# Group 0 of a hybrid decoder layer: four weight blocks cast and multiplied by halves of their rows, and the first row tiles normalised in another order

## The chip, the cores and the metric

The kernel runs on all 8 cores of one Trainium2 chip. Each core works on its own part of the batch with the same program, and nothing passes between cores. The metric is the device time of the slowest core in microseconds (us), as the median over runs; less is better. TensorE (PE) multiplies matrices into PSUM, VectorE (DVE) and ScalarE (ACT) do elementwise work and empty PSUM, GpSimd (POOL) does small elementwise work and issues the transfers that cast fp32 weights to bf16, and SyncE (SP) issues the other transfers.

## The reference

One layer of a hybrid trunk, for 8 prompts of 2048 tokens (one for each core, behind 16 meta tokens) and 128 sample tokens (16 for each core):

```python
h = RMSNorm(x) * g_mix
u, q, f, v, og, ga, gb = split(h @ w_in)          # 512 columns each, ga and gb 1024
ya = (pool_mix(u) @ w_pool * pool_scale) @ w_a    # trailing means over 2, 4, 8, 16 tokens, minus the token
fg = lb + (1 - lb) * sigmoid(f);  k = 1 - fg;  q = silu(q)
S_t = diag(fg_t) S_{t-1} + k_t outer v_t;  o_t = S_t^T q_t     # 4 heads of 128 x 128
yb = (RMSNorm(o) * g_onorm * silu(og)) @ w_b
x  = x + (sigmoid(ga) * ya + sigmoid(gb) * yb) @ w_out
x  = x + relu(RMSNorm(x) @ w_up)^2 @ w_down;  y = RMSNorm(x)
```

## The kernel before

A core's 2048 prompt tokens are worked through as four groups of 512, and then the MLP runs over the same four groups. Group 0 also carries 32 rows more, the 16 sample rows and the 16 meta rows (tile -1 in the code), so its transposed activations `hT[0]` have 544 columns: 32, and then four row tiles of 128 (tiles 0 to 3).

The weights of `w_in` are nine blocks of 1024 rows by 512 columns (`f, v, u, q, og, gb0, ga0, ga1, gb1`), each held in SBUF as `wblk[slot]`, 8 row slices (k = 0 to 7) of 128 x 512. A block is fetched and cast by one transfer from POOL's queue. Block `f` is issued as soon as row tile 0 has landed, `v` behind the norm of the first tiles, and the others from the list `more` at fixed places of the planner.

**The start.** `rms1` sums a tile's squares on ACT, takes the power -1/2 on POOL (an add at L644 and a pow at L576) and scales the tile (on DVE, L651, for tiles 0, 1, -1 and 2; on ACT for tile 3). Its second part turns the tile with 8 transposes on PE (L621), and DVE multiplies the result by `gmix` into `hT[0]` (L576; called an eviction below). Between them stand 13 matmuls on constants (`warm`, L1246), whose result nobody reads.

**The projections.** `f`, `u` and `q` are made transposed, one head at a time: `fm` (L595) runs 8 row slices x 2 column chunks of 272 for a head, 16 matmuls into two PSUM banks, and ACT empties the pair. `v` and `og` are made row tile by row tile: `tm` (L607), 8 matmuls of 512 columns into one bank. Every block has one dependency: its first matmul waits until the whole block has landed, and `fm` waits for all five row tiles.

**The order.** There is no scheduler at run time. Each engine runs its instructions in the order in which the Python code adds them; a planner `Timeline` counts units (one for each head or tile) and adds side work when its due time in units has come. For group 0 the order of units is f (4 heads), v (tiles -1 to 3), u (4), q (4), og (5 tiles). Behind f stand the decay factors of the four heads, at times counted from the end of f (`b0`): `prep_ln` on ACT (Ln, one for each head), `prep_scan` on DVE (a scan at L676, a copy, a subtraction), `prep_exp` on ACT (two Exp), `prep_k` on DVE (L696). They are due at 0 (Ln of all heads, scans of heads 0 and 1), 2 (Exp of head 0, scan of head 2), 4 (Exp of head 1, scan of head 3), 6 and 7. `meta_1` (due 9; 4 transposes, L725) needs all four `prep_k`; `meta_2` (due 10.1; 4 matmuls, L734) follows. `prep_q` on DVE multiplies q by the decay, 1.5 units behind each head's eviction, and the pooling sums of u run on DVE too. The first tile of the recurrence (`r_tile(0, 0)`, part `a`: transposes at L752 and score matmuls at L762, which stand between `og` of tile 0 and of tile 1) reads all four heads of `qt`, so it waits for the last `prep_q`. `sample_pool` (L861 and L849) is a stretch of small fp32 matmuls further on in group 0.

## Time and profile before

| | us |
|---|---|
| time, median of 3 runs | 899.56 (899.15 to 900.22) |
| time of the profiled execution | 899.98 |
| its span, slowest core (core 0) | 898.4 |
| spans of the 8 cores | 894.7 to 898.4 |
| PE busy, core 0 | 866.9 (96%) |
| DVE, ACT, POOL busy | 418.2, 354.4, 122.1 |

The span is the time from the first to the last instruction of a core; the profiled execution's time is 1.6 us above it. PE is busy nearly throughout, so the time is the sum of PE's instructions and of the short stretches in which it waits.

### The profile page before, as it was taken

The numbers are of one execution on the slowest core, as the hardware profiler recorded it, in microseconds if no ns is written. First come the engines' busy times: TensorE is split into PE (matmuls) and PEld (weight loads), VectorE is DVE, ScalarE is ACT, GpSimd is POOL, SyncE is SP. The second block draws the span as 40 slices with busy tenths as digits, with TensorE's granted clock in tenths as the row PEclk, the third lists the DMA queues.
The fourth block names the chain that finished last, engine by engine and source line by source line (L and its number), as shares of the span: only waits on it lengthen the run. The fifth ranks groups of instructions, "written<-read, shape, count | busy, mean of one in ns | idle before, by whom it ended". The sixth has DMA issues, their size and how long they took to land.

```text
span 898.4 us, 14902 instructions; the slowest of 8 cores (894.7 to 898.4 us)
## 1 busy us (share of the span) xinstructions
PE 866.9 (96%) x4864; PEld 449.6 (50%) x4945; DVE 418.2 (47%) x695; ACT 354.4 (39%) x625; POOL 122.1 (14%) x190
## 2 busy tenths in 40 slices
PE   4999999999999999999999999999999999999996
PEld 2667654444444444465444444444444444688443
DVE  4574565777487676754544114441144412234122
ACT  3654536564465627541333313332233312233222
POOL 4113320244004511243000000000000000000000
PEclk9999999999999999999999999999999999999999
DMA  9999952448414768978999042200420011200121
GB/s 173 163 169 197 185 144 102 124 120 192 165 47 136 177 192 177 171 106 121 217 204 181 7 137 80 63 1 24 117 94 0 1 47 48 74 1 1 34 67 67
DMA packets 91463, 97.24 MB, mean 108 GB/s; under 512 B 37725, under 2 KB 72157, under 8 KB 91372
## 3 DMA queue, kind: packets, MB, share of 16 engines
q1 hardware_dynamic: 67404, 65.88, 25.7%
q0 software_dynamic: 23984, 30.41, 23.9%
q8 instruction: 41, 0.67, 0.3%
q14 instruction: 34, 0.28, 0.1%
HBM read 92.35 MB, written 26.11 MB: 132 GB/s over the span
## 4 chain that ended last, share of the span: by engine, by line
PE 86%; DVE 4%; issue 4%; ACT 4%; DMA 1%; POOL 0%; DVEq 0%; ACTq 0%; SPq 0%; POOLq 0%
PE ps L595 48%; PE ps L1357 24%; PE ps L607 8%; ACT arena L573 3%; PE ps L1054 2%; DVE arena L576 1%; DVE arena L676 1%; DVE arena L696 1%; DMA arena<-xp 1%; PE ps L621 1%; PE ps L1246 1%; PE ps L906 0%; PE ps L762 0%; PE ps L779 0%; PE ps L1355 0%
## 5 line engine op out<-in xcount | busy, mean ns | idle before, releaser
L595 PE MATMUL ps<-arena 128*128 128x512 bf16 (+2 forms) x2675 | 489.8, 338 | 7.0 <-ACT arena L573 2.4
L595 PEld LDWEIGHTS ps<-arena 128*128 128x128 bf16 x2720 | 261.0, 98 | 211.9 <-issue 16.0
L573 ACT ACTIVATE arena<-ps 128x512 f32<-128x512 f32 (+7 forms) x318 | 185.8, 597 | 293.7 <-PE ps L595 205.9
L573 ACT ACTIVATE arena<-arena 128x1024 bf16<-128x1024 f32 (+6 forms) x234 | 152.2, 666 | 243.4 <-DVE arena L1371 167.6
L1357 PE MATMUL ps<-arena 128*128 128x512 bf16 x1003 | 220.6, 379 | 1.2 <-issue 0.2
L576 DVE TENSOR_TENSOR arena<-arena 128x512 bf16<-128x512 f32 (+6 forms) x214 | 146.4, 691 | 134.7 <-ACT arena L573 125.6
L1357 PEld LDWEIGHTS ps<-arena 128*128 128x128 bf16 x1024 | 100.0, 98 | 121.4 <-issue 1.3
L576 DVE TENSOR_TENSOR arena<-ps,arena 128x512 f32<-128x512 f32 (+4 forms) x153 | 105.9, 708 | 74.2 <-PE ps L595 17.4
L607 PE MATMUL ps<-arena 128*128 128x512 bf16 (+2 forms) x469 | 106.6, 379 | 0.9 <-issue 0.3
L1371 DVE SCALAR_TENSOR_TENSOR arena<-ps,arena 128x1024 f32<-128x1024 f32 (+2 forms) x18 | 22.0, 1222 | 152.5 <-PE ps L1357 138.2
L576 POOL TENSOR_TENSOR arena<-arena 128x512 f32<-128x512 bf16 (+7 forms) x78 | 77.8, 1004 | 74.7 <-DMA arena<-sth 23.6
L607 PEld LDWEIGHTS ps<-arena 128*128 128x128 bf16 (+2 forms) x480 | 45.9, 97 | 56.3 <-issue 1.7
L1380 DVE SCALAR_TENSOR_TENSOR arena<-arena 128x1024 f32<-128x1024 f32 (+2 forms) x18 | 22.0, 1224 | 34.4 <-ACT arena L573 34.4
L676 DVE TENSOR_TENSOR_SCAN arena<-arena 128x512 f32<-128x512 bf16 (+1 forms) x16 | 19.6, 1228 | 22.1 <-ACT arena L573 22.1
L888 DVE TENSOR_SCALAR arena<-arena 128x512 bf16<-128x512 bf16 (+2 forms) x56 | 19.0, 340 | 2.8
L690 POOL COPY arena<-arena 128x4 f32<-128x4 f32 x16 | 6.8, 422 | 94.4 <-ACT arena L573 94.4
L621 PE MATMUL ps<-arena 128*128 128x128 bf16 (+1 forms) x56 | 5.7, 265 | 12.6 <-DVE arena L651 12.6
L576 DVE TENSOR_TENSOR ps<-ps,arena 128x512 f32<-128x512 f32 x16 | 11.1, 694 | 9.6 <-PE ps L906 9.6
L1054 PE MATMUL ps<-arena 128*128 128x512 bf16 x63 | 14.2, 379 | 0.1
L766 DVE CAST_PREDICATED arena<-arena,ps 128x512 bf16<-128x512 uint32 x16 | 11.0, 686 | 6.2 <-PE ps L763 6.0
L573 ACT ACT_TABLE_LOAD x9 | 11.5, 1283 | 1.5 <-PE ps L595 1.3
L696 DVE SCALAR_TENSOR_TENSOR arena<-arena 128x512 bf16<-128x512 f32 (+1 forms) x16 | 11.7, 751 | 0.8 <-ACT arena L573 0.8
(97 smaller groups left out, 237.1 us busy)
## 6 DMA issues: line engine op xcount, KB each, us to landing
arena<-xp SPq DMA_DIRECT2D x32, 512.0 KB, 6.7
arena<-w_in POOLq DMA_DIRECT2D x9, 1024.0 KB, 20.5
x1d<-arena SPq DMA_DIRECT2D x16, 512.0 KB, 5.2
arena<-w_up POOLq DMA_DIRECT2D x8, 1024.0 KB, 12.7
arena<-x1d SPq DMA_DIRECT2D x16, 512.0 KB, 4.6
y_p<-arena SPq DMA_DIRECT2D x15, 512.0 KB, 2.9
arena<-w_down POOLq DMA_DIRECT2D x5, 1024.0 KB, 25.5
h2d<-arena SPq DMA_DIRECT2D x16, 256.0 KB, 4.6
```

Source lines behind the costliest of these rows:

```text
L573: P.add("act", lambda h: h.activation(out=out, in_=in_, func=func, **kw), reads=reads, writes=writes)
L576: P.add(eng, lambda h: h.tensor_tensor(out=out, in0=a, in1=b, op=op), reads=reads, writes=writes)
L595: i = h.matmul(ps[:, bb, 0:m], lhsT=wfn(k), rhs=rfn(k, c, m), start=(k == 0), stop=(k == K - 1))
L607: i = h.matmul(ps[0:rows, b, :], lhsT=lfn(k), rhs=rfn(k), start=(k == 0), stop=(k == K - 1))
L621: i = h.transpose(out=o[:, k, 0:rows], in_=src[0:rows, k * 128:(k + 1) * 128], identity=ident_b[0:rows, 0:rows])
L676: P.add("dve", lambda h: h.tensor_tensor_scan(out=t2[:, c:544], data0=smask[:, c - 16:528], data1=t2[:, c:544], initial=0.0, op0=ALU.mult, ...
L696: P.add("dve", lambda h: h.scalar_tensor_tensor(out=kt[:, h_, c:544], in0=t1[:, c:544], scalar=oml[:, h_:h_ + 1], in1=T3[i][:, c - 16:528] ...
L888: P.add("dve", lambda h: h.tensor_scalar(out=X[:, k, c:n], in0=X[:, k, c:n], scalar1=w[:, k:k + 1], scalar2=None, op0=ALU.mult), reads=buf ...
L1054: i = h.matmul(ps[:, b + half, :], lhsT=mT[:, k, 0:128], rhs=wo[:, k, half * 512:(half + 1) * 512], start=(k == 0), stop=(k == 7))
L1357: x = h.matmul(ps[0:rows, b + half, :], lhsT=aT[:, f, c:c + rows], rhs=rhs, start=(f == 0), stop=(f == 31))
L1371: P.add("dve", lambda h: h.scalar_tensor_tensor(out=sl, in0=src, scalar=s_(2), in1=sl, op0=ALU.mult, op1=ALU.add), reads=bsrc + [bst] + bx ...
L1380: P.add("dve", lambda h, c0=c0, c1=c1: h.scalar_tensor_tensor(out=xi[0:rows, c0:c1], in0=xi[0:rows, c0:c1], scalar=s_(5), in1=gfin[0:rows, ...
```

## The change

It touches group 0 and what stands ahead of it.

- The blocks f, v, u and q are fetched and cast in two transfers each (`load_half`, 4 row slices each), and each half has a dependency of its own. The second half of f is issued by POOL between the norm of tile 0 and that of tile 1; the halves of v, u and q behind the norms. The other blocks stay whole.
- f: `by_halves(..., True)`: row slices 0 to 3 of heads 0, 1, 2 for column chunk 0 (12 matmuls; needs tiles -1, 0, 1), the same for chunk 1 (needs tiles 1, 2, 3), then slices 4 to 7 of heads 0, 1, 2 (8 matmuls and an eviction each), then all of head 3 (16 matmuls).
- v: slices 0 to 3 of all five tiles, then slices 4 to 7 with an eviction for each.
- u and q: as f, with both chunks together.
- The PSUM banks are written out by hand. The planner's units add up as before.
- At the start the five squares come first, then POOL's norms, DVE's scaling and PE's transposes of tiles 0, 1, -1, and the evictions of 0, 1, -1; tiles 2 and 3 are scaled on ACT. Three `warm` matmuls are left of 13.

```diff
-        r_w = [region(o_w + 8192 * i, 8192, 1) for i in range(9)]
+        r_w = [region(o_w + 8192 * i, 8192, 2) for i in range(9)]
...
         def load_block(n):
-            wcast(wblk[SLOT[n]], w_in[:, C0[n]:C0[n] + 512].rearrange("(k p) n -> p k n", p=128), r_w[SLOT[n]].bufs[0])
+            P.add("pool", lambda h: h.dma_start(out=wblk[SLOT[n]], in_=w_in[:, C0[n]:C0[n] + 512].rearrange("(k p) n -> p k n", p=128), max_dma_last_dim=4096), writes=r_w[SLOT[n]].bufs, dma=True)
+
+        def load_half(n, j, deps=()):
+            P.add("pool", lambda h: h.dma_start(out=wblk[SLOT[n]][:, 4 * j:4 * j + 4, :], in_=w_in[512 * j:512 * j + 512, C0[n]:C0[n] + 512].rearrange("(k p) n -> p k n", p=128), max_dma_last_dim=4096),
+                  reads=list(deps), writes=[r_w[SLOT[n]].bufs[j]], dma=True)
...
-        P.add("pool", lambda h: h.dma_start(out=wblk[SLOT["f"]], in_=w_in[:, 1024:1536].rearrange("(k p) n -> p k n", p=128), max_dma_last_dim=4096),
-              reads=r_x0[0].bufs, writes=r_w[SLOT["f"]].bufs, dma=True)
-        more = [lambda: load_block("u"), lambda: load_block("q"), lambda: load_block("og"), lambda: load_block("gb0"),
+        load_half("f", 0, r_x0[0].bufs)
+        more = [lambda: (load_half("u", 0), load_half("u", 1)), lambda: (load_half("q", 0), load_half("q", 1)), lambda: load_block("og"), lambda: load_block("gb0"),
...
+            def part(W, m, b, k0, k1, c, rd):
+
+                def mm(h):
+                    for k in range(k0, k1):
+                        for cc in c:
+                            i = h.matmul(ps[:, b + cc, 0:272], lhsT=W[:, k, m * 128:(m + 1) * 128], rhs=H[:, k, 272 * cc:272 * cc + 272], start=(k == 0), stop=(k == 7))
+                    return i
+                P.add("pe", mm, reads=rd, writes=[b_ps[b + cc] for cc in c])
+
+            def by_halves(blk, bk, evs, by_chunk):
+                W, bw = wblk[SLOT[blk]], r_w[SLOT[blk]].bufs
+                both = [(bH[4], bH[0], bH[1]), (bH[1], bH[2], bH[3])]
+                for c in ((0,), (1,)) if by_chunk else ((0, 1),):
+                    for m in range(3):
+                        tl.unit(lambda: part(W, m, bk[m], 0, 4, c, [bw[0]] + [x for cc in c for x in both[cc]]), 0.25 * len(c))
+                for m in range(4):
+                    def second(m=m):
+                        b = bk[m]
+                        part(W, m, b, 0 if m == 3 else 4, 8, (0, 1), bw + bH)
+                        evs(m)(ps[:, b:b + 2, 0:272], [b_ps[b], b_ps[b + 1]], lambda a: a.rearrange("p (a b) -> p a b", a=2))
+                    tl.unit(second, 1.0 if m == 3 else 0.5)
+
+            def v_by_halves(bk):
+                W, bw = wblk[SLOT["v"]], r_w[SLOT["v"]].bufs
+                for j in range(2):
+                    for t in range(-1, 4):
+                        def half(t=t, j=j):
+                            c, n = (0, 32) if t < 0 else (base + 128 * t, 128)
+                            b = bk[t]
+
+                            def mm(h):
+                                for k in range(4 * j, 4 * j + 4):
+                                    i = h.matmul(ps[0:n, b, :], lhsT=H[:, k, c:c + n], rhs=W[:, k, :], start=(k == 0), stop=(k == 7))
+                                return i
+                            P.add("pe", mm, reads=[bH[t], bw[j]], writes=[b_ps[b]])
+                            if j:
+                                ev_v(t)(ps[0:n, b, :], [b_ps[b]])
+                        tl.unit(half, 0.5)
...
-            for m in range(4):
-                U(lambda: u_f(m))
+            if g == 0:
+                by_halves("f", (5, 1, 3, 5), ev_f, True)
+            else:
+                for m in range(4):
+                    U(lambda: u_f(m))
...
-                U(lambda: u_v(-1))
+                v_by_halves({-1: 1, 0: 2, 1: 3, 2: 4, 3: 0})
             activate(r_q)
-            seq = [(u_v, t) for t in range(4)] + [(u_u, m) for m in range(4)] + [(u_q, m) for m in range(4)]
-            for fn, i in seq if g == 0 else ((u_v, 0), (u_v, 1), (u_u, 0), (u_v, 2), (u_u, 1), (u_v, 3), (u_q, 0), (u_q, 1), (u_u, 2), (u_q, 2), (u_u, 3), (u_q, 3)):
+            if g == 0:
+                by_halves("u", (1, 3, 5, 0), ev_u, False)
+                by_halves("q", (2, 4, 0, 2), ev_q, False)
+                bank[0] = 0
+            for fn, i in () if g == 0 else ((u_v, 0), (u_v, 1), (u_u, 0), (u_v, 2), (u_u, 1), (u_v, 3), (u_q, 0), (u_q, 1), (u_u, 2), (u_q, 2), (u_u, 3), (u_q, 3)):
...
+        def turn(t):
+            n, xo, bo = first[t][2], first[t][6], first[t][7]
+            turned[t] = transposes(xo, n, [bo])
+
+        def evict(t):
+            n, dst, bdst = first[t][2], first[t][4], first[t][5]
+            o, bo = turned[t]
...
-        m = {t: mk(t) for t in (0, 1, -1, 2, 3)}
-        load_block("v")
-        scaled = {t: m[t][0] for t in m}
-        evict = {t: m[t][1] for t in m}
-        scaled[0]()
-        scaled[1]()
-        evict[0]()
-        warm(2)
-        scaled[-1]()
-        evict[1]()
-        warm(2)
-        scaled[2]()
-        scaled[3]()
-        evict[-1]()
-        evict[2]()
+            P.add("pe", mm, reads=r_AT[0].bufs + [b_smask], writes=[b_ps[4]])
+
+        for t in (0, 1, -1, 2, 3):
+            square(t)
+        root(0)
+        load_half("f", 1)
+        scale(0, False)
+        turn(0)
+        root(1)
+        scale(1, False)
+        turn(1)
+        root(-1)
+        scale(-1, False)
+        turn(-1)
+        evict(0)
+        root(2)
+        scale(2, True)
+        root(3)
+        scale(3, True)
+        evict(1)
+        evict(-1)
         warm(3)
-        evict[3]()
-        warm(6)
+        turn(2)
+        evict(2)
+        turn(3)
+        evict(3)
+        load_half("v", 0)
+        load_half("v", 1)
         bounds()
```

`ev_f`, `ev_q`, `ev_u` and `ev_v` are the evictions of before under names. What the code order makes of this is shown at three places.

PE at the start, before (L621 transposes, L1246 `warm`, L595 block f):

```order
L1246 MATMUL ps<-arena 128x512 x2
L621 MATMUL ps<-arena 128x32 [waits e_dve]
L621 MATMUL ps<-arena 128x32 x7
L621 MATMUL ps<-arena 128x128 [waits e_dve]
L621 MATMUL ps<-arena 128x128 x7
L1246 MATMUL ps<-arena 128x512 x3
L621 MATMUL ps<-arena 128x128 [waits e_act]
L621 MATMUL ps<-arena 128x128 x7
L1246 MATMUL ps<-arena 128x512 x6
L595 MATMUL ps<-arena 128x272 [waits e_dve,d_pool_0]
L595 MATMUL ps<-arena 128x272 x31
```

and with the change (L624 transposes, L1333 `warm`, L988 `part`):

```order
L624 MATMUL ps<-arena 128x32 x7
L1333 MATMUL ps<-arena 128x512 x3
L624 MATMUL ps<-arena 128x128 [waits e_act]
L624 MATMUL ps<-arena 128x128 x7
L624 MATMUL ps<-arena 128x128 [waits e_act,e_dve]
L624 MATMUL ps<-arena 128x128 x7
L988 MATMUL ps<-arena 128x272 [waits d_pool_0,e_dve]
L988 MATMUL ps<-arena 128x272 x7
L988 MATMUL ps<-arena 128x272 [waits e_dve]
L988 MATMUL ps<-arena 128x272 x3
L988 MATMUL ps<-arena 128x272 [waits e_dve]
L988 MATMUL ps<-arena 128x272 x11
```

Block f now stands right behind the transposes of tile 3, and its wait for the last eviction has moved behind its first 12 matmuls.

ACT behind the four Ln, before (128x528 and 128x512 from `arena` are the two Exp of a head, 32x512 and 128x512 from `ps` evictions of v, 128x544 one of u):

```order
L573 ACTIVATE arena<-ps 32x512 [waits e_pe]
L573 ACTIVATE arena<-ps 128x512 [waits e_pe]
L573 ACTIVATE arena<-arena 128x528 [waits e_dve]
L573 ACTIVATE arena<-arena 128x512 [waits e_act]
L573 ACTIVATE arena<-ps 128x512 [waits e_pe] x2
L573 ACTIVATE arena<-arena 128x528 [waits e_dve]
L573 ACTIVATE arena<-arena 128x512 [waits e_act]
L573 ACTIVATE arena<-ps 128x512 [waits e_pe]
L573 ACTIVATE arena<-ps 128x544 [waits e_pe]
```

and with the change:

```order
L576 ACTIVATE arena<-arena 128x528 [waits e_dve]
L576 ACTIVATE arena<-arena 128x512 [waits e_act]
L576 ACTIVATE arena<-ps 32x512 [waits e_pe]
L576 ACTIVATE arena<-ps 128x512 [waits e_pe] x2
L576 ACTIVATE arena<-arena 128x528 [waits e_dve]
L576 ACTIVATE arena<-arena 128x512 [waits e_act]
L576 ACTIVATE arena<-ps 128x512 [waits e_pe] x2
L576 ACTIVATE arena<-arena 128x528 [waits e_dve]
L576 ACTIVATE arena<-arena 128x512 [waits e_act]
L576 ACTIVATE arena<-ps 128x544 [waits e_pe]
```

Head 0's Exp now stand ahead of all of v's evictions, and head 1's ahead of those of tiles 2 and 3, where before three tiles and tile -1 went ahead of head 1's.

DVE from the first q eviction (the CAST at L964 before, L967 now) to the last `prep_q`, before:

```order
L964 CAST arena<-arena 128x16 [waits e_act]
L576 TENSOR_TENSOR arena<-arena 128x512
L833 SCALAR_TENSOR_TENSOR arena<-arena 128x512 [waits e_dve]
...
L576 TENSOR_TENSOR arena<-arena 128x512 [waits e_act]
L964 CAST arena<-arena 128x16 [waits e_act]
L576 TENSOR_TENSOR arena<-arena 128x512
L964 CAST arena<-arena 128x16 [waits e_act,e_dve]
L576 TENSOR_TENSOR arena<-arena 128x512 x2
L828 TENSOR_REDUCE arena<-arena 128x1
```

and with the change:

```order
L967 CAST arena<-arena 128x16 [waits e_act]
L579 TENSOR_TENSOR arena<-arena 128x512
L967 CAST arena<-arena 128x16 [waits e_act,e_dve]
L579 TENSOR_TENSOR arena<-arena 128x512
L836 SCALAR_TENSOR_TENSOR arena<-arena 128x512 [waits e_dve]
...
L579 TENSOR_TENSOR arena<-arena 128x512
L967 CAST arena<-arena 128x16 [waits e_act]
L579 TENSOR_TENSOR arena<-arena 128x512 x3
L831 TENSOR_REDUCE arena<-arena 128x1 [waits e_dve]
```

Both stretches hold the same 18 instructions (4 casts, 8 products and sums, 2 at L833/L836 and 4 small copies) in another order, with a cast of a q head first and the last head's `prep_q` last. On PE the first cast's head was the first 16 matmuls of q before; now it is complete after 32, with `meta_2` among them.

## Rows read from the trace of the kernel before

**Rows 1.** The page, part 4: chain that ended last, share by engine.

```profile
PE 86%; DVE 4%; issue 4%; ACT 4%; DMA 1%; POOL 0%; DVEq 0%; ACTq 0%; SPq 0%; POOLq 0%
```

**Rows 2.** Waits of PE, core 0: in all, times, longest.

```profile
PE ps L621 <- DVE arena L651: 12.6, 2, 11.2
```

**Rows 3.** Timeline of PE, core 0: start, duration, group [idle before].

```profile
17.35 1.48 PE L1246 MATMUL ps<-arena 128*128 128x512 bf16 x3
18.63 1.06 PE L621 MATMUL ps<-arena 128*128 128x128 bf16 x8
19.48 1.95 PE L1246 MATMUL ps<-arena 128*128 128x512 bf16 x5
21.27 7.57 PE L595 MATMUL ps<-arena 128*128 128x272 bf16 x64
28.78 1.90 PE L607 MATMUL ps<-arena 128*32 128x512 bf16 x8
...
45.30 0.38 PE L725 MATMUL ps<-arena 128*32 128x128 bf16 x4 [0.19 <-DVE arena L696]
45.76 3.87 PE L595 MATMUL ps<-arena 128*128 128x272 bf16 x32
...
57.28 0.39 PE L752 MATMUL ps<-arena 128*128 128x128 bf16 x4
57.60 0.24 PE L762 MATMUL ps<-arena 128*64 128x128 bf16 x1
```

**Rows 4.** Timeline of PE, core 7: the last `warm` group.

```profile
19.60 2.73 PE L1246 MATMUL ps<-arena 128*128 128x512 bf16 x6
```

**Rows 5.** Timeline of DVE, POOL and ACT at the start, core 0.

```profile
12.07 0.75 DVE L651 TENSOR_SCALAR arena<-arena 128x1024 bf16<-128x1024 f32 x1 [0.98 <-POOL arena L576]
...
12.34 0.90 POOL L576 TENSOR_TENSOR arena<-arena 32x1 f32<-32x1 f32 x1
...
15.10 1.34 POOL L576 TENSOR_TENSOR arena<-arena 128x1 f32<-128x1 f32 x1
...
16.59 1.15 ACT L573 ACTIVATE arena<-arena 128x1024 bf16<-128x1024 f32 x1 [2.98 <-POOL arena L576]
...
19.80 1.22 DVE L576 TENSOR_TENSOR arena<-ps,arena 128x1024 bf16<-128x1024 bf16 x1 [0.91 <-PE ps L621]
```

**Rows 6.** POOL's timeline, core 0: the issues of blocks f, and v and u.

```profile
8.04 1.02 POOL L530 DMA_DIRECT2D arena<-w_in  x1 [7.35 <-DMA arena<-xp]
...
15.62 2.17 POOL L507 DMA_DIRECT2D arena<-w_in  x2
```

**Rows 7.** DMA issues, us to landing: block f (7:10).

```profile
arena<-w_in POOLq DMA_DIRECT2D x1, 1024.0 KB, 12.1
```

**Rows 8.** The same for block v (15:16.7), and for `pack` (0:1.4).

```profile
arena<-w_in POOLq DMA_DIRECT2D x1, 1024.0 KB, 12.8
arena<-pack SPq DMA_DIRECT2D x1, 168.0 KB, 3.0
```

**Rows 9.** Timeline of ACT, core 0.

```profile
29.00 0.62 ACT L573 ACTIVATE arena<-ps 128x544 f32<-128x544 f32 x1 [1.28 <-PE ps L595]
...
34.54 1.36 ACT L573 ACTIVATE arena<-arena 128x528 f32<-128x528 f32 x2
35.81 1.07 ACT L573 ACTIVATE arena<-ps 128x512 bf16<-128x512 f32 x2
37.12 1.36 ACT L573 ACTIVATE arena<-arena 128x528 f32<-128x528 f32 x2 [0.24 <-DVE arena L576]
...
47.85 1.28 ACT L573 ACT_TABLE_LOAD   x1 [1.26 <-PE ps L595]
```

**Rows 10.** Timeline of DVE, core 0: the first q cast, the last two `prep_q`.

```profile
49.87 0.52 DVE L964 CAST arena<-arena 128x16 bf16<-128x16 f32 x1 [3.94 <-ACT arena L573]
...
55.92 1.29 DVE L576 TENSOR_TENSOR arena<-arena 128x512 bf16<-128x512 f32 x2
```

**Rows 11.** Stretch 81 to 86 us, core 0; the third last column is the granted clock.

```profile
81.00:86.00 5.00, 5.00 (x32) 3.38 (x30) 1.38 (x5) 1.18 (x2) 1.54 (x2) 0.66 1.06 215
```

More of the change, by code:

```diff
@@ L1234, in load_h2_first, with square, root, scale @@
             load_h2(0)
-        def mk(t):
-            if t < 0:
-                return rms1(xr[i_sp], r_x[i_sp].bufs + [b_meta], 32, 4, hT[0][:, :, 0:32], r_hT[0].bufs[4], False, None, True)
-            return rms1(x0[t], r_x0[t].bufs, 128, t, hT[0][:, :, 32 + 128 * t:160 + 128 * t], r_hT[0].bufs[t], False, (xn0[t], r_xn0[t].bufs[0]), t < 3)
+        xnpos[0] += 1
+        first = {t: (x0[t], r_x0[t].bufs, 128, t, hT[0][:, :, 32 + 128 * t:160 + 128 * t], r_hT[0].bufs[t], xn0[t], r_xn0[t].bufs[0]) for t in range(4)}
+        first[-1] = (xr[i_sp], r_x[i_sp].bufs + [b_meta], 32, 4, hT[0][:, :, 0:32], r_hT[0].bufs[4], xn[0], r_xn[0].bufs[0])
+        def square(t):
+            xi, bx, n, z, _, _, xo, bo = first[t]
+            act(xo[0:n, :], xi[0:n, :], AF.Square, bx, [bo, b_st[z]], scale=1.0 / 32.0, accum_out=st[0:n, 8 * z:8 * z + 1])
+        def root(t):
+            n, z = first[t][2:4]
+            P.add("pool", lambda h: h.tensor_scalar(out=st[0:n, 8 * z + 1:8 * z + 2], in0=st[0:n, 8 * z:8 * z + 1], scalar1=EPS, scalar2=None, op0=ALU.add), reads=[b_st[z]], writes=[b_st[z]])
+            tt(st[0:n, 8 * z + 2:8 * z + 3], st[0:n, 8 * z + 1:8 * z + 2], mhalf[0:n, 0:1], ALU.pow, [b_st[z], b_mh], [b_st[z]], eng="pool")
+        def scale(t, on_act):
+            xi, bx, n, z, _, _, xo, bo = first[t]
+            sc = st[0:n, 8 * z + 2:8 * z + 3]
+            if on_act:
+                act(xo[0:n, :], xi[0:n, :], AF.Copy, bx + [b_st[z]], [bo], scale=sc)
+            else:
+                P.add("dve", lambda h: h.tensor_scalar(out=xo[0:n, :], in0=xi[0:n, :], scalar1=sc, scalar2=None, op0=ALU.mult), reads=bx + [b_st[z]], writes=[bo])
+        turned = {}
+        def turn(t):
[4 more added lines that the diff above has]
+            o, bo = turned[t]
+            tt(dst, o, gmix.unsqueeze(2).to_broadcast([128, 8, n]), ALU.mult, [bo, b_pk], [bdst])
         def warm(n):
```

28 lines of the change are left out of this document (18 added, 10 removed).

## The prediction

> **What bounds the kernel now.** I read the page first: the chain that ended last is PE for 86% of the span [rows 1], and PE is busy for 96% of it. So a microsecond that PE gains counts only if PE's later instructions can also come a microsecond earlier. PE's waits are few. The one that stands out is 12.6 us in two waits of the first transposes for DVE's scaling [rows 2], which is the start of the kernel.
>
> The timeline of PE on core 0 then shows group 0 as a row of blocks without holes: f from 21.27, v from 28.78, `meta_1` at 45.30, the transposes of the recurrence's first tile at 57.28, its scores (L762) at 57.60 [rows 3]. The reader is to see two things. In front of f stand matmuls on constants that take 1.48 us for three, that is some 0.43 us each, while f's 64 matmuls of 272 columns take 7.57 us, 0.118 us each; by their columns the first run at the lower level (1.2 GHz) and the second at the higher (2.4 GHz). And f starts a quarter microsecond behind the last eviction, which ran from 19.80 for 1.22 us to 21.02 [rows 5].
>
> Then I looked at which other engine stands close behind PE. On DVE the stretch from the first cast of q at 49.87 to the end of the last `prep_q`, 55.92 + 1.29 = 57.21, is 7.34 us with no idle time shown in it [rows 10]. L762 needs that result and starts at 57.60 [rows 3]: DVE is only 0.39 us ahead there. That is the narrow place on which the forecast rests.
>
> **The start.** f no longer stands behind the fourth eviction, but behind the transposes of tile 3. ACT scales tile 3 from 16.59 for 1.15 us, because POOL's last pow ran 1.34 us from 15.10 [rows 5]; nothing of the change makes that later, and POOL's pows took 0.90 and 1.34 us beside DVE's work, so some may be shorter in the new order. Scaled at 17.74, turned by 18.75 at the latest (0.15 us to hand over and 8 transposes at the lower clock, 0.85 us by the start-to-start of 18.63 and 19.48 [rows 3]); I take 18.5, with 18.0 and 18.75 as bounds. The second issue of f now stands in POOL's queue between the norms of tiles 0 and 1, and what waits behind it are the other norms. The whole issue took 1.02 us [rows 6]; a first half that is shorter by a part of this brings the norm of tile 0 forward and a second half behind it uses that up, so I put the two at nothing, and at 0.3 us later if they are not. DVE's part does not delay it: scale of tile 1 at 12.07 + 0.75 [rows 5], tile -1 at about 13.3 to 14.0, evictions of 0 and 1 at 1.22 us each and of -1 at a third of that (estimate), so chunk 0 is ready at about 16.9.
>
> The clock takes part of this back. Before, the matmuls on constants were paid at the lower clock while PE had nothing else: five of them from 19.48 took 1.95 us [rows 3], neither 5 x 0.43 nor 5 x 0.21, so the clock rose there, at about 20.5. Now f itself runs until then at half rate: from 18.5 to 20.5 it does 1.0 us less. f ends, and v starts, at 18.5 + 7.5 + 1.0 = **27.0 against 28.78, 1.8 us earlier**. Bounds: with the clock high from the beginning, the last eviction (at 19.9) and 52 matmuls behind it give 26.0, so 2.8 us; with a rise as late as on core 7, where six matmuls on constants took 2.73 us from 19.60 and so all were slow until 22.2 [rows 4], 27.9, so 0.9 us.
>
> **The halves.** f landed at 8.04 + 12.1 = 20.1, v at 15.62 + 12.8 = 28.4 [rows 6 to 8]. PE took v up 0.4 us after it landed, so without the halves nothing of the 1.8 us would survive at v. With them, v's first half should land near the middle, at 24.3, before 27.0; its second at 28.4, before PE comes to it at 27.0 + 4.3 = 31.3 (20 matmuls at 0.215 us). The four more issues cost POOL under 1 us each by the 1.02 us of a whole one [rows 6], which the transfers ahead in the queue hide; if that cover were gone, v would land by that much later and still in time.
>
> **Behind f.** I count from V, the start of v. Before, ACT evicts f's last head at V + 0.22, starts Exp of head 0 at V + 5.76 and of head 1 at V + 8.34, there released by DVE [rows 9]. These are chains of Ln and scans, whose instructions are the same, so these times from V stay. What is new is ACT's order: Exp of head 0 ends at about V + 7.0, then come the evictions of v's tiles -1, 0 and 1 (two took 1.07 us [rows 9], so 1.6 us) to V + 8.6, then Exp of head 1 to V + 9.9, and only then tile 2, to V + 10.45. PE has finished v at V + 8.6 and u's first part at V + 9.55. Its next part wants the banks of v's tile 2: **a new wait of about 1.05 us**. If it is absent because ACT is ahead, it is 0. Then 56 matmuls (6.6 us) to V + 17.2 and `meta_1` (0.46 us, by 45.30 and 45.76 [rows 3]) to V + 17.65.
>
> In q the halves put the first parts of three heads (24 matmuls, 2.85 us) and `meta_2` (as `meta_1`, 0.35 us) ahead of the rest of head 0 (0.95 us): head 0 is complete at V + 21.8. Before it was at 47.7 = V + 18.9, a hand-over before ACT's table load at 47.85 [rows 9]. The order of the 18 DVE instructions behind it changes and their sum does not. So DVE's first cast moves from V + 21.1 to V + 24.0, and its 7.34 us end at V + 31.3. PE would reach L762 at about V + 29.4 (32 matmuls, 16 of 512 columns, four transposes), so it waits there **about 2 us**, and L762 starts at V + 31.4, where before it was 57.60 - 28.78 = V + 28.8. Behind L762 everything is as before.
>
> **The sum.** -1.8 us at the start, +2.6 us from V to L762 (1.05 from ACT's order, 1.9 from the 16 more matmuls ahead of q's head 0, 0.35 less small differences for `meta_2`, less the 0.39 us that DVE was ahead): +0.8 us. The profiled execution's 899.98 (span 898.4 and 1.6 around it) becomes 900.8. It lies 0.42 above the median of the runs, so in the median 899.56 becomes **900.4 us**, 0.1% slower, which is no difference: 0.2% (1.8 us) is about what a measurement of this kernel can tell from none.
>
> **The rivals.**
>
> *The waits move as I say.* 900.4, between 899.4 and 901.4 with the bounds of the start. Chance 0.45.
>
> *One of them is missing.* Without the wait at u, or with the clock high early, one microsecond comes off: 899.4, from 898.6 to 899.8. For it speaks that the wait at u is the difference of two long sums (V + 10.6 and V + 9.55); against it, that ACT keeps its order and was released by DVE for head 1 before as well. Chance 0.17.
>
> *DVE does not hold L762.* If the DVE stretch is not all work, or q's first head comes in time, PE sets the pace: it reaches L762 at V + 28.3, at 55.3 instead of 57.6, 2.3 us earlier: 897.3, faster. Against it speaks that no idle time is shown in the 7.34 us [rows 10]. Chance 0.13.
>
> *The clock falls in the new wait.* The one place where it fell before is 81 to 86 us, with a mean granted clock of 0.66 over 5 us [rows 11], behind the small matmuls of `sample_pool`: 0.34 x 5 = 1.7 us lost at 1.2 GHz. The new wait at L762 has no matmul for 2 us, with few columns ahead of it (v's like tile -1 of `og`) and transposes. If that lets the clock fall on the slowest core, 1.7 us come on top of 900.4 (it decides from 1.0 us lost on): 902.1, slower. For it speaks that the fall at 82 needed no long stop of PE; against it that PE works at full width on both sides. Chance 0.15.
>
> *The clock rises late.* Ten matmuls at the start are gone. If f is slow for 3 us more than I take, 1.5 us come on top: 901.9. Chance 0.05.
>
> *The halves land late.* A transfer has a part of its own that does not shrink: the 168 KB of `pack` took 3.0 us [rows 8]. If two halves paid it one behind the other, v's second half would come behind two extra ones at 28.4 + 6.0 = 34.4 instead of before 31.3, 3.1 us of waiting: 903.5. Against it: 8.3 us lie between the landings of f and v although v was issued 4.5 us before f landed, so issues overlap. Chance 0.05. The Trainium skill speaks against the halves here: "DMA: Bandwidth & Descriptors", section "Anatomy of one DMA — SWDGE (gpsimd) path", gives such a transfer a fixed part of about 2.0 us, and its section "Bandwidth" advises transfers of at least 1 MiB. By its 2.0 us, an estimate, v's second half would land at 32.4 and the time be 901.5. By the trace the landings of blocks follow each other while the queue is full, so I give the rule the chance of this rival.
>
> **How the numbers follow.** The likeliest is 900.4. The range from 898.6 to 902.2 leaves out the case in which DVE does not hold L762 (0.13) and that of late halves (0.05). Faster by over 0.2% (below 897.8) is the third case: 0.13. Slower (above 901.4) are the last three, less a little of the late rise that stays below: 0.21 to 0.24, I take 0.21. The rest, 0.66, is no difference. The likeliest case's own range is 899.4 to 901.4.
>
> **What would show it.** In the profile after: v starts near 27.0; f's first matmuls take 0.23 us and later ones 0.12; ACT's Exp of head 1 stands ahead of the eviction of v's tile 2 and PE waits about 1 us for ACT between u's first and second part, near 36.5; `meta_1` near 44.2; ACT's table load for q near 49; PE waits for DVE at L762's successor (L765) about 2 us, near 57; and from there on all is 0.8 us later than before. The prediction is wrong if that wait is short, if v has to wait for its second half, or if the granted clock falls behind a wait.

## The result, and the profile after

The changed kernel is slower: 902.5 us median against 900.09 us for the kernel before on the same chip (10 runs each), a ratio of 1.0027 with a 95% interval of 1.0016 to 1.0037, so some 2.4 us. The median lies 0.3 us above the range I gave (898.6 to 902.2), and the forecast of 900.4 misses it by 2.1 us. Three executions of the changed kernel and one of the other ran in a slower state: the ratio leaves them out, and without them the medians are 902.2, at the edge of the range, and 900.1.

The page of the profiled execution names core 3 as the slowest, and the chain that ended last is of the same make as before, as in [rows 1]:

```profile
span 900.6 us, 14983 instructions; the slowest of 8 cores (897.2 to 900.6 us)
...
PE 85%; DVE 5%; issue 4%; ACT 3%; DMA 1%; POOL 0%; DVEq 0%; SPq 0%; ACTq 0%; POOLq 0%
```

The timeline of PE on that core, which answers to [rows 3]:

```profile
14.88 1.46 PE L1333 MATMUL ps<-arena 128*128 128x512 bf16 x3
16.29 2.16 PE L624 MATMUL ps<-arena 128*128 128x128 bf16 x16
18.25 8.52 PE L988 MATMUL ps<-arena 128*128 128x272 bf16 x64
26.70 9.12 PE L1015 MATMUL ps<-arena 128*32 128x512 bf16 x40
35.66 1.09 PE L988 MATMUL ps<-arena 128*128 128x272 bf16 x8
37.44 6.65 PE L988 MATMUL ps<-arena 128*128 128x272 bf16 x56 [0.69 <-ACT arena L576]
44.02 0.40 PE L728 MATMUL ps<-arena 128*32 128x128 bf16 x4
44.35 2.95 PE L988 MATMUL ps<-arena 128*128 128x272 bf16 x24
...
47.56 2.95 PE L988 MATMUL ps<-arena 128*128 128x272 bf16 x24
50.80 2.01 PE L988 MATMUL ps<-arena 128*128 128x272 bf16 x16 [0.29 <-ACT arena L576]
52.75 3.73 PE L610 MATMUL ps<-arena 128*32 128x512 bf16 x16
56.32 0.39 PE L755 MATMUL ps<-arena 128*128 128x128 bf16 x4
58.34 0.22 PE L765 MATMUL ps<-arena 128*64 128x128 bf16 x1 [1.64 <-DVE arena L831]
```

The reader is to see f at 18.25 where it was at 21.27, v at 26.70 where it was at 28.78, and then three waits that were not there: 0.69 us in u and 0.29 us in q for ACT, and 1.64 us for DVE at the scores of the recurrence's first tile. Those scores start at 58.34, before at 57.60: +0.74 us.

ACT's timeline shows the first of these waits made. The second pair of v's tiles is emptied at 36.72, behind Exp of head 1, as [rows 9] let expect; the table load for q stands at 48.74:

```profile
34.03 1.52 ACT L576 ACTIVATE arena<-ps 32x512 bf16<-32x512 f32 x3
35.46 1.35 ACT L576 ACTIVATE arena<-arena 128x528 f32<-128x528 f32 x2
36.72 1.07 ACT L576 ACTIVATE arena<-ps 128x512 bf16<-128x512 f32 x2
...
48.74 1.28 ACT L576 ACT_TABLE_LOAD   x1 [0.42 <-PE ps L988]
50.03 1.66 ACT L576 ACTIVATE arena<-ps 128x544 f32<-128x544 f32 x3
```

DVE's stretch, as in [rows 10], now begins at 50.76 behind 6.90 us of idle time and ends at 58.09, when PE has nothing else to do:

```profile
50.76 0.18 DVE L967 CAST arena<-arena 128x16 bf16<-128x16 f32 x1 [6.90 <-ACT arena L576]
...
56.20 1.89 DVE L579 TENSOR_TENSOR arena<-arena 128x512 bf16<-128x512 f32 x3
```

So much was forecast. But 0.74 is a third of 2.2, by which the span of the slowest core grew (898.4 to 900.6). I cut each core's timeline at four places: start of v, scores of the first tile, first matmul of `sample_pool`, end of the span.

| stretch | before | after |
|---|---|---|
| start of v to scores | 28.82 on 7 cores, 28.43 on core 1 | 31.63 or 31.64 on all 8 |
| scores to `sample_pool` | 21.39 | 21.36 |
| `sample_pool` to end, clock falls there | 819.41 to 819.47 | 820.80 to 820.87 |
| the same, clock stays up | 817.79 to 817.83 | 819.17 to 819.24 |

(The last two rows are two kinds of core: on some the granted clock falls behind `sample_pool`, as in [rows 11], on some it does not, and 1.6 us lie between them in either kernel. In after, core 1 with 820.3 and core 7 with 821.7 stand by themselves.) **Behind `sample_pool`, where the change touches nothing, 1.4 us are lost, on both kinds of core.** In the order in which they stand there, the instructions of every engine are the same as before. Core by core the two sums agree with the time: on the slowest cores v starts 2.1 us earlier, the scores come 2.8 us later behind it, and the back takes 1.4 us more, together +2.2.

### The profile page after: what moved, and what is told of

Read it like the earlier page. It is cut to its first block, busy times and chain, and to the rows that moved or that the text cites. A ratio compares the mean times of both kernels' runs of the same rounds, so it can differ in the third digit from the quotient of the medians.

```text
span 900.6 us, 14983 instructions; the slowest of 8 cores (897.2 to 900.6 us)
## 1 busy us (share of the span) xinstructions
PE 870.6 (97%) x4935; PEld 448.2 (50%) x4935; DVE 417.3 (46%) x694; ACT 355.5 (39%) x626; POOL 124.8 (14%) x194
## 4 chain that ended last, share of the span: by engine, by line
PE 85%; DVE 5%; issue 4%; ACT 3%; DMA 1%; POOL 0%; DVEq 0%; SPq 0%; ACTq 0%; POOLq 0%
PE ps L598 45%; PE ps L1453 25%; PE ps L610 8%; ACT arena L576 3%; PE ps L988 2%; DVE arena L579 2%; PE ps L1108 2%; DVE arena L679 1%; DMA arena<-meta 1%; DVE arena L699 1%; PE ps L909 0%; PE ps L765 0%; PE ps L782 0%; PE ps L1451 0%; PE ps L775 0%
## 5 line engine op out<-in xcount | busy, mean ns | idle before, releaser
L598 PE MATMUL ps<-arena 128*128 128x512 bf16 (+2 forms) x2528 | 470.8, 343 | 5.1 <-ACT arena L576 3.7
L576 ACT ACTIVATE arena<-arena 128x1024 bf16<-128x1024 f32 (+7 forms) x235 | 153.3, 667 | 243.4 <-DVE arena L1467 170.3
L610 PE MATMUL ps<-arena 128*128 128x512 bf16 (+2 forms) x440 | 98.6, 379 | 0.0
L610 PEld LDWEIGHTS ps<-arena 128*128 128x128 bf16 (+2 forms) x440 | 42.2, 97 | 51.3 <-issue 1.1
L988 PE MATMUL ps<-arena 128*128 128x272 bf16 x192 | 24.2, 286 | 1.0 <-ACT arena L576 1.0
L988 PEld LDWEIGHTS ps<-arena 128*128 128x128 bf16 x192 | 18.9, 100 | 5.7 <-issue 1.5
L624 PE MATMUL ps<-arena 128*128 128x128 bf16 (+1 forms) x56 | 5.6, 264 | 12.7 <-DVE arena L1316 12.5
```

Of the source, the lines that this page charges most:

```text
L576: P.add("act", lambda h: h.activation(out=out, in_=in_, func=func, **kw), reads=reads, writes=writes)
L598: i = h.matmul(ps[:, bb, 0:m], lhsT=wfn(k), rhs=rfn(k, c, m), start=(k == 0), stop=(k == K - 1))
L610: i = h.matmul(ps[0:rows, b, :], lhsT=lfn(k), rhs=rfn(k), start=(k == 0), stop=(k == K - 1))
L988: i = h.matmul(ps[:, b + cc, 0:272], lhsT=W[:, k, m * 128:(m + 1) * 128], rhs=H[:, k, 272 * cc:272 * cc + 272], start=(k == 0), stop=(k == 7))
```

## The experiments

Two questions: what makes up the +2.8 us from v to the scores, and where the 1.4 us at the back come from. For the second I had two theories. A: an engine stumbles, that is, starts an instruction some 0.3 us late, where its stream of instructions passes from one fetched block to the next; the change gave ACT four instructions more at the start (1607 for 1603), DVE three fewer (1579 for 1582), so the stumbles fall on other instructions. B: PE's later start meets transfers and POOL's work in another phase.

**q head by head.** The changed kernel with this in place of q's halves (the last argument is left out here; the two transfers of q stay):

```
-                by_halves("q", (2, 4, 0, 2), ev_q, False)
+                for m, b in enumerate((2, 4, 0, 2)):
+                    def whole(m=m, b=b):
+                        part(wblk[SLOT["q"]], m, b, 0, 8, (0, 1), r_w[SLOT["q"]].bufs + bH)
+                        ev_q(m)(ps[:, b:b + 2, 0:272], [b_ps[b], b_ps[b + 1]], ...)
+                    tl.unit(whole, 1.0)
```

> The changed kernel with q of group 0 run head by head again (16 matmuls each, the same banks); f, v and u stay in halves. Theory (q's first head is complete too late, and DVE's casts and products behind it hold the scores of the recurrence's first tile): DVE's first cast comes 2.0 to 2.3 us earlier, PE's wait of 1.64 us for DVE at the second part of that stage goes, and from the start of v to the scores are 30.1 us instead of 31.64. Rival (DVE is late there from its work on f and u, whatever q does): the wait stays and the 31.6 stay. The wait of 0.69 us in u stays in both. From 105 us to the end the instructions are the same, but the numbers of instructions ahead are not: 794.2 us there if what happened behind group 0 hangs on anything but their number, 793.0 to 795.0 if on that. Time: 901.0 us by the theory, 902.5 by the rival.

Measured: 900.49 us, ratio 1.0003 (0.9993 to 1.0013). Start of v to scores 30.93 or 30.94 us on all cores, so 0.7 us off and not 1.5: DVE's first cast came 2.3 us earlier (at 48.49 on core 3, where v starts at 26.70 as in the changed kernel), but DVE then ran out of work twice, for q's second and third head, while u's window sums stood behind:

```profile
48.49 0.17 DVE L967 CAST arena<-arena 128x16 bf16<-128x16 f32 x1 [4.62 <-ACT arena L576]
49.13 0.17 DVE L967 CAST arena<-arena 128x16 bf16<-128x16 f32 x1 [0.47 <-ACT arena L576]
...
51.41 0.17 DVE L967 CAST arena<-arena 128x16 bf16<-128x16 f32 x1 [0.91 <-ACT arena L576]
```

The theory was half right: q's halves delay DVE, but the wait at the scores stays at 1.38 us, by the order of DVE's own work. And from `sample_pool` to the end four of the six cores on which the clock falls need 819.4 to 819.5 us, as in the kernel before, not the changed kernel's 820.85, though v and the scores start when they did there. ACT's and DVE's streams have 1606 and 1581 instructions here. That was the first sign for theory A.

**u's banks.** `by_halves("u", (1, 3, 5, 0), ...)` becomes `by_halves("u", (1, 5, 3, 0), ...)`.

> The changed kernel with other PSUM banks for u's second and third head (5 and 3 for 3 and 5), so that the second head's first part needs no bank that ACT has yet to empty of v's tile 2; q stays in halves. Theory (the 0.69 us wait in u is for that eviction and moves all behind it): the wait is gone or under 0.1 us, from the start of v to the scores are 30.9 to 31.0 us instead of 31.64. Rival (ACT is then late for q's first head, whose banks are u's): the wait turns up a few us later and 31.4 or more stay. The number of instructions of each engine is the same except one less on PE, so from 105 us to the end 794.0 to 794.3 us. Time: 901.8 by the theory, 902.4 by the rival.

Measured: 902.24 us, ratio 1.0027 (1.0016 to 1.0037); 31.48 us from v to the scores. The rival holds: the wait in u is gone and one of 0.60 us stands in front of q, for the same engine:

```profile
35.78 7.58 PE L988 MATMUL ps<-arena 128*128 128x272 bf16 x64
43.35 0.38 PE L728 MATMUL ps<-arena 128*32 128x128 bf16 x4
44.33 2.94 PE L988 MATMUL ps<-arena 128*128 128x272 bf16 x24 [0.60 <-ACT arena L576]
```

So the choice of banks moved the wait and took off only 0.16 us; ACT, which waits for DVE between its Exps, is late for one bank or the other. From `sample_pool` to the end it is 820.9, as in the changed kernel, with the same streams on ACT and DVE.

**Both edits.**

> Both edits: q head by head and u's other banks. If the two waits are independent: from the start of v to the scores 29.3 to 29.5 us (31.64 less 1.5 less 0.7), with the start of v near 26.7 to 27: the scores of the first tile at about 56.3 instead of 58.34 (changed kernel) and 57.60 (before). Time: 900.3 us with the 794.2 us from 105 us to the end of the changed kernel, 898.9 with the 792.8 of the kernel before. Rival (DVE's chain is the next bound): 30.1, time 900.9.

Measured: 899.75 us, ratio 0.9999 (0.9989 to 1.0008); from v to the scores 30.77, with the 0.60 in front of q and 1.38 at the scores. Neither of my two numbers (29.3 to 29.5, and 30.1): the waits are not independent, and DVE's end is the bound, 0.7 us later than I had it.

**One stream, four instructions longer.** The kernel before with two tiny activations at ACT's start:

```
+        for _ in range(2):
+            P.add("act", lambda h: h.activation(out=st[:, 56:58], in_=eps, func=AF.Sigmoid), reads=[b_eps], writes=[b_st[7]])
```

> The kernel before with two tiny activations on a constant more at ACT's start (four instructions with their waits, which is by how many ACT's stream is longer in the changed kernel), in time in which ACT waits for x. Theory A (what came on top behind group 0 in the changed kernel are stalls where an engine's stream crosses into a block of instructions that has yet to be fetched, and the crossings fall elsewhere since the streams have other lengths): from 105 us to the end 0.3 to 0.9 us more or less than 792.76, by steps of about 0.3 us at places of ACT (157, 207 or 776 us), although nothing else is changed: 793.0 to 793.6. Theory B (later start against transfers, or DVE against POOL): 792.7 to 792.8, and time as before within 0.1 us.

Measured: 900.69 us, ratio 1.0010 (1.0001 to 1.0019). Up to the scores nothing moves (28.82 us on seven cores, 28.47 on one); from `sample_pool` to the end 820.3 us (818.63 where the clock stays up), in place of 819.44: **0.9 us from four instructions in idle time 150 us and more ahead**. One of the places, at the scores of group 1 on core 1. First the kernel before, ACT and then PE, then the run:

```profile
154.63 1.46 ACT L573 ACTIVATE arena<-arena 128x512 f32<-128x512 f32 x3 [0.54 <-DVE arena L696]
...
164.70 0.22 PE L762 MATMUL ps<-arena 128*64 128x128 bf16 x1 [0.43 <-DVE arena L576]
```

```profile
156.14 1.46 ACT L575 ACTIVATE arena<-arena 128x512 f32<-128x512 f32 x3 [0.82 <-DVE arena L698]
...
166.22 0.22 PE L764 MATMUL ps<-arena 128*64 128x128 bf16 x1 [0.72 <-DVE arena L578]
```

ACT starts 0.28 us later behind the instruction that released it, and PE waits 0.29 us longer ten microseconds on. The changed kernel has the same 0.82 and 0.72 there. PE's waits grow by the same amount at two places more, again first the kernel before and then the run:

```profile
205.64 2.53 PE L595 MATMUL ps<-arena 128*128 128x512 bf16 x11 [0.60 <-DVE arena L576]
...
775.22 1.96 PE L595 MATMUL ps<-arena 128*128 128x264 bf16 x16 [0.55 <-ACT arena L573]
```

```profile
207.43 2.75 PE L597 MATMUL ps<-arena 128*128 128x512 bf16 x12 [0.88 <-ACT arena L575]
...
777.32 1.85 PE L597 MATMUL ps<-arena 128*128 128x264 bf16 x15 [0.83 <-ACT arena L575]
```

The three (0.29, 0.28 and 0.28 us) are the whole 0.85.

Then I numbered each engine's records in the traces, from 0. In every kernel and on every core ACT's records number 59 + 128 n come late. From the changed kernel (only those that are no wait themselves and follow a wait instruction, since there the usual distance is known; the same on all 8 cores within 0.02 us):

```
engine  usual distance behind a wait (median)   at numbers 59 + 128 n
ACT     0.062 us                                0.34 to 0.36 us, 6 of 6
DVE     0.066 us                                0.42 to 0.48 us, 4 of 5 (one 0.10)
```

So a stumble costs 0.28 us on ACT and 0.35 us on DVE. Over the fourteen kernels here, 8 cores each, it is there in 503 of 503 such records of ACT and in 480 of 512 of DVE. Of 93,000 records with other numbers that stand behind a wait on an engine with nothing left to do, none is more than 0.2 us behind it. The three places of the run above are ACT's records 315, 443 and 1467. In the kernel before, whose ACT stream is four shorter, 315 and 1467 fall on wait instructions.

The stumble goes with fetched instructions by the page's list of DMA queues, which is the same for both kernels:

```profile
q8 instruction: 41, 0.67, 0.3%
q14 instruction: 34, 0.28, 0.1%
```

34 packets of 8 KB each are on q14. The trace of the changed kernel has 1671, 1577, 492 and 640 records of ACT, DVE, POOL and SP (ACT's with reads of its accumulator and table loads, which my count of the stream leaves out), and in these the number 59 + 128 n comes up 13, 12, 4 and 5 times: 34 as well, and 34 in the kernel before. But the stumbling record does not wait for such a packet. In none of ACT's 503 cases is one under way between the wait and the late record; the next one starts 0.63 to 7.1 us behind it (on core 3 of the changed kernel 0.68 us behind record 315, 1.69 behind 443). So the lost time goes with the passage into another block of 128, and a fetch follows it; what the engine does in that time no run here shows. The Trainium skill, "Runtime: NRT & Kernel Launch", section "Instruction fetch mechanics", calls the crossing of a block mostly hidden and puts a block at 16 KiB. The runs here differ: 128 instructions between stumbles, and 0.28 to 0.35 us each, which is hidden only where the engine has slack.

**Plain copies.** The eight runs below leave out the 37 transposes by DMA, all behind group 0: each is a plain `dma_start` of the same bytes between the same tiles, so that the later groups compute on other numbers. First the two kernels themselves:

> The kernel before with its 37 transposes by DMA (behind group 0) left out: a plain copy of the same bytes between the same tiles stands in place of each, so that the later groups work on other numbers. It is the base for the runs beside it. No instruction of PE, ACT, DVE or POOL is changed and their streams are as long as before, so the start, the start of v to the scores (28.82 us) and, where no copy comes later than its transpose did, the 819.4 us from sample_pool's first matmul to the end stay (817.8 on a core whose clock does not fall there). If the copies are later, that stretch is some us longer, in the runs beside it by the same amount.

> The changed kernel with the same 37 transposes by DMA left out (plain copies in their place). If what came on top behind group 0 in the changed kernel hangs on the place of its instructions in the streams (theory A), it comes on top here too: the stretch from sample_pool's first matmul to the end is 1.0 to 1.6 us longer than in the kernel before with the same copies. If it came from the changed kernel's later start against its transfers, transposes above all (theory B), it is the same within 0.3 us.

Measured: 899.90 us, ratio to the kernel before 1.0001 (0.9992 to 1.0009), and 902.28 us, 1.0025 (1.0015 to 1.0034). All stretches are those of the two kernels with transposes, 819.4 and 820.8 at the back. So the copies are a fair base, and theory B loses its likeliest carrier, the transposes.

**DVE's stream made as long as before.** The changed kernel with three memsets of one scratch column each.

> The changed kernel with plain copies in place of the transposes by DMA, and three tiny memsets on scratch columns more at DVE's start (0.06 us each, in time in which DVE waits), so that as many instructions stand ahead of DVE's work behind group 0 as in the kernel before; ACT's stream stays four longer. Theory A: the stretch from sample_pool's first matmul to the end is 0.3 to 0.7 us shorter than in the changed kernel with the same copies. Theory B: the same within 0.1 us.

Measured: 901.88 us, 1.0017 (1.0008 to 1.0026). From `sample_pool` to the end 820.3, which is 0.57 less; 0.36 of that is PE's wait near 778 us, 0.83 us for 1.19. But scores to `sample_pool` now take 21.73, 0.37 more: DVE's record 187 (59 + 128) had become a cast on which PE waits. With the 0.87 of ACT's four instructions, 0.57 make 1.44 of the 1.4 us to be explained. And 820.3 is also what the kernel before takes with ACT's four more, that is, with the same two lengths and without the change: behind `sample_pool` the change has no effect but by these lengths.

**One instruction.** Both edits, and one tiny activation at ACT's start, 1607 for 1606.

> Plain copies in place of the transposes by DMA; both edits (q head by head, u's other banks), and one tiny activation on a constant more at ACT's start (0.2 us, in time in which ACT waits for x). It brings ACT's stream from 1606 to 1607 instructions. Theory A: from sample_pool's first matmul to the end 820.1 to 820.5 us in place of 819.45 (on a core where the clock falls; 1.6 us less on one where it does not): one instruction costs some 0.8 us, and the time is 900.5 where both edits alone gave 899.75. Theory B: 819.45 and 899.75.

Measured: 900.70 us, 1.0007 (0.9998 to 1.0016); at the back 820.3 where both edits alone had 819.45. One instruction of 0.2 us, in idle time, costs 0.85 us, at the same three places.

**v whole.** The changed kernel with `load_block("v")` in place of v's two `load_half`, and v run tile by tile, 8 matmuls each.

> Plain copies in place of the transposes by DMA; the changed kernel with v of group 0 loaded by one transfer and run tile by tile on the same banks; the new start and the halves of f, u and q stay. Theory (the halves of v are what lets its matmuls start before it has all landed): v lands near 28.2 and its first matmul waits for the DMA, so v starts at 28.0 to 28.6 instead of 25.4 to 26.9 and the gain of the start is gone; time 903.3 to 904.3 where the changed kernel has 902.3. Rival (v's landing is hidden anyway, since f lands earlier by its own halves): v starts as in the changed kernel, time 902.3.

Measured: 904.67 us, 1.0053 (1.0039 to 1.0066). v starts at 26.0 to 29.4 us. On two cores PE does not wait for it, on six it waits 1.9 to 3.1 us. The slowest core:

```profile
18.02 8.02 PE L988 MATMUL ps<-arena 128*128 128x272 bf16 x64
28.40 10.54 PE L1214 MATMUL ps<-arena 128*32 128x512 bf16 x40 [2.35 <-DMA arena<-w_in]
```

The halves do what they are for: in the changed kernel v's two halves landed at 24.1 and 27.3 us on core 3, here the whole block at 28.2. Above what I expected stands 0.4 us more: behind that wait v takes 10.54 us, on cores whose clock stays up 8.90, and the windows on this core show a granted clock of 0.70 in 28.4 to 34 us (in the changed kernel 1.00; PEclk is the number behind POOL's):

```profile
28.40:34.00 5.60, 5.60 (x18) 2.00 (x19) 4.40 (x8) 2.93 (x5) 0.89 (x1) 0.70 1.12 187
```

Behind a wait of 2.35 us part of v ran at the lower level of 1.2 GHz. The same shows on the three other cores that waited over 2.1 us here (2.17, 3.02 and 3.11), and not on those that waited 1.88 and 2.01; behind the waits of 1.4 to 1.6 us at the scores nothing of the kind shows either.

**DVE's order.** Both edits, and u's first two window sums ahead of q's casts, with q on other banks:

```
-            a, b = (((5.0, 5.0), (4.6, 4.6), (7.0, 8.0), (7.6, 8.6)) if g == 0 else ...
+            a, b = (((1.5, 1.5), (1.4, 1.4), (7.0, 8.0), (7.6, 8.6)) if g == 0 else ...
-                for m, b in enumerate((2, 4, 0, 2)):
+                for m, b in enumerate((1, 3, 0, 3)):
```

> Plain copies in place of the transposes by DMA, and on top of both edits (q head by head, u's other banks) two more: the window sums of u's first two heads stand ahead of q's first cast on DVE (4.3 us of its work, into the 4.4 us in which it had nothing before that cast), and q's heads stand on banks 1, 3, 0 and 3, of which the first were emptied by ACT before u's end. Theory (what holds the scores of the first tile is the order of DVE's work and of PSUM's banks, not its sum): the waits of 0.60 us in front of q and of 1.38 us at the scores go, and from the start of v to the scores are 28.7 to 28.9 us (30.77 with both edits alone); the time is 1.6 to 2.2 us under that of the kernel before with the same copies, unless the places in the streams (ACT 1606, DVE 1582 instructions) cost up to 0.5 us. Rival (the sums of u are late themselves, since ACT evicts u only from 42.9 us on, and DVE has no room before q): from the start of v to the scores 29.8 us or more, and the time at most 1.0 us under it.

Measured: 898.75 us, 0.9988 (0.9979 to 0.9996); v to scores 29.84. That is the rival's number, but not by its mechanism: the wait at the scores is gone, so DVE had room before q. The wait in front of q, for ACT, grew to 1.11 us: I had put q's first head on banks 1 and 2, and bank 1 is also u's last head's, emptied last. With banks 5, 3, 0 and 2:

> Plain copies in place of the transposes by DMA; the kernel with the early window sums, and q's heads on banks 5, 3, 0 and 2, so that q's first head needs the pair that ACT empties first of those used (u's second head) and not the pair of u's last head, which is what it waited 1.11 us for. Theory: that wait goes down to 0 to 0.2 us, meta_2 may wait 0.2 us for bank 6, and from the start of v to the scores are 28.9 to 29.2 us in place of 29.84; the time is 898.0 in place of 898.75. Rival (ACT empties no bank of u in time, since it waits for DVE before it): 29.5 us or more, time 898.5 or more.

Measured: 897.91 us, 0.9976 (0.9967 to 0.9985), 29.15 us. PE on core 0 has one wait left, 0.29 us for bank 6:

```profile
42.61 0.38 PE L728 MATMUL ps<-arena 128*32 128x128 bf16 x4
43.08 3.87 PE L988 MATMUL ps<-arena 128*128 128x272 bf16 x32
47.24 0.38 PE L737 MATMUL ps<-arena 32*128 32x128 bf16 x4 [0.29 <-ACT arena L576]
...
54.93 0.39 PE L755 MATMUL ps<-arena 128*128 128x128 bf16 x4
55.24 0.24 PE L765 MATMUL ps<-arena 128*64 128x128 bf16 x1
```

**The stumble put where it costs nothing.** The same with one memset of a scratch column more at DVE's start.

> The run beside it (early window sums, banks 5, 3, 0, 2) with one tiny memset more at DVE's start. In the traces so far each engine's instruction number 59 + 128 n (counted over all its records) follows the one before it 0.30 to 0.45 us later where others follow in 0.06. With DVE's stream at 1582 the one numbered 187 is a cast of the fourth tile's end on which PE waits near 75 us. Theory A: at 1583 it is the wait instruction ahead of that cast, which is waiting anyhow, so that the scores to sample_pool are 21.36 us in place of 21.75; the gap of 0.3 to 0.45 us stands one instruction earlier; behind sample_pool up to 0.5 us either way. Theory B: nothing moves by 0.1 us.

Measured: 897.27 us, 0.9969 (0.9958 to 0.9981). Scores to `sample_pool` 21.40 in place of 21.75, the rest as it was, on all cores. The cast in question and PE's wait for it, on core 1 with 1582 instructions, then with 1583:

```profile
73.33 0.69 DVE L885 CAST arena<-ps 128x512 bf16<-128x512 f32 x1 [0.75 <-PE ps L755]
...
74.16 2.01 PE L598 MATMUL ps<-arena 128*128 128x272 bf16 x16 [0.74 <-DVE arena L885]
```

```profile
72.10 0.69 DVE L887 CAST arena<-ps 128x512 bf16<-128x512 f32 x1 [0.40 <-PE ps L884]
...
72.94 2.01 PE L600 MATMUL ps<-arena 128*128 128x272 bf16 x16 [0.39 <-DVE arena L887]
```

This version takes 2.8 us less than the kernel before (900.1 in its comparison), and by p1 the copies are no part of that. With the transposes it was not run.

All runs in one table, streams in instructions, stretches in us on most cores (single ones stand apart by up to 1.6 us in the back); the back where the clock falls (1.6 less where not). From "before, copies" on, all have the plain copies:

| kernel | ACT, DVE | v to scores | scores to `sample_pool` | back | median |
|---|---|---|---|---|---|
| before | 1603, 1582 | 28.82 | 21.39 | 819.44 | 900.09 |
| after | 1607, 1579 | 31.64 | 21.36 | 820.85 | 902.50 |
| q head by head | 1606, 1581 | 30.93 | 21.36 | 819.45 | 900.49 |
| u's banks | 1607, 1579 | 31.48 | 21.36 | 820.9 | 902.24 |
| both edits | 1606, 1581 | 30.77 | 21.36 | 819.45 | 899.75 |
| before, ACT + 4 | 1607, 1582 | 28.82 | 21.40 | 820.3 | 900.69 |
| before, copies | 1603, 1582 | 28.82 | 21.40 | 819.45 | 899.90 |
| after, copies | 1607, 1579 | 31.64 | 21.36 | 820.85 | 902.28 |
| after, DVE + 3 | 1607, 1582 | 31.64 | 21.73 | 820.3 | 901.88 |
| both, ACT + 1 | 1607, 1581 | 30.76 | 21.36 | 820.3 | 900.70 |
| early sums | 1606, 1582 | 29.85 | 21.75 | 819.5 | 898.75 |
| v whole | 1607, 1579 | 30.6 to 32.2 | 21.36 | 820.85 | 904.67 |
| early sums, banks | 1606, 1582 | 29.15 | 21.75 | 819.45 | 897.91 |
| the same, DVE + 1 | 1606, 1583 | 29.15 | 21.40 | 819.5 | 897.27 |

The column of the back follows the two lengths alone: 1603 or 1606 on ACT give 819.45, 1607 gives 820.3, and 1607 with 1579 gives 820.85, whatever the start and the waits of group 0. POOL's stream differs too (478 records before, 492 in the changed kernel), without effect: with both edits it is 492 and the back 819.45. Theory B, which would have it follow the start, is out. Not tested by themselves are the halves of f and u and the new order at the start.

## Why the prediction was right and wrong

- **The start** held: f at 18.25 (18.5), v at 26.70 (27.0, bounds 26.0 to 27.9). f's 64 matmuls took 8.52 us and not 7.57: they stand 0.23 us apart up to 20.1 us and 0.12 us from there on, so 0.95 us went to the lower clock, forecast 1.0. (The column of the granted clock reads 1.00 there already; only the distances show it.)
- **The halves** landed in time, v's at 24.1 and 27.3 us for 24.3 and 28.4, and v whole shows that without them PE waits up to 3.11 us (2.35 on the slowest core). The rival of late halves had no effect here: on no core does PE wait for a second half. The fixed part of about 2.0 us for each transfer, which the Trainium skill, "DMA: Bandwidth & Descriptors", section "Anatomy of one DMA — SWDGE (gpsimd) path", states, did not add up here: over the cores v was complete at 25.1 to 27.9 us in two transfers and at 25.5 to 29.1 in one.
- **The wait in u** was there, behind Exp of head 1, at 0.69 us for 1.05.
- **DVE holds the scores**: start of v to scores 31.64 for 31.4, wait 1.64 for 2.0. The right mechanism; q's 0.29 us for ACT was not foreseen and makes up the difference. As to its cause, the head-by-head run corrects me: of the wait only some 0.3 us were q's halves, the rest was the order of DVE's work, in which u's sums stood behind q's casts. So the terms of my +2.6 us do not stand by themselves, and that their sum came within 0.2 us is in part luck: I gave q's 16 more matmuls 1.9 us, and without them 0.7 us of the stretch go; I gave the wait in u 1.05 us, and with other banks 0.16 go; with both edits 1.95 of the 2.82 us remain.
- **At the scores** the net was +0.74 for +0.8, and the clock did not fall in the new wait.
- **The step that failed** is "Behind L762 everything is as before": +1.4 us for 0. In its place the runs showed that the length of an engine's stream ahead of a place counts: 0.87 us for ACT's four instructions more, 0.57 for DVE's three fewer, since every 128th record of these engines comes some 0.3 us late. I looked at the order of the instructions behind group 0, which is the same, and not at their numbers. With this term the sum is 0.8 + 1.4 = 2.2, measured 2.4.
- No rival named it. The time fell near that of the one in which the clock falls (902.1), by another mechanism.

## What to carry to other kernels

Count each engine's instructions before and after a change: where a kernel waits for ACT or DVE with no slack, a stumble of 0.3 us for each 128 instructions may land there or not, and a difference of 0.1% may be that alone; one scratch instruction more or fewer tells. When a stage is brought forward, write down for its consumer the order of each engine's queue, since work that was hidden behind the old stage's end (here u's window sums) becomes the bound of the new. Splitting a transfer pays where PE would start before it has landed, and splitting its matmuls delays the first complete output, so only those stages should be split that would wait.

## What was not expected of the hardware

ACT's and DVE's records 59 + 128 n come 0.28 and 0.35 us late, on every core, and on ACT the packets of the instruction queue start behind them and not ahead. One instruction of 0.2 us in idle time cost 0.85 us, at three places 150 us and more later. Behind a wait of 2.35 us for a DMA TensorE's granted clock was 0.70 over the next 5.6 us, and v's 40 matmuls took 10.54 us for 8.90. POOL and SP, and PE with its 41 packets of 16 KB, may stumble in the same way: that was not looked at.
